# One 1 MB load per expert block into two ring slots, in place of two 512 KB loads of half rows

## The chip, the cores and the metric

The kernel runs on one core of a Trainium2 chip. The metric is device time in microseconds of one execution. Before the change, three executions took 3808.77, 3834.93 and 3835.82 us (median 3834.93).

## What is computed

The reference is one encoder layer, applied to two requests of 256 tokens each, model width 2048, all in float32. A normalised input goes through one combined projection; two kinds of attention and two gates are merged and added to the input. The second half of the layer is a product-key expert layer, and that is the part the change touches:

```
q = (h @ w_pq);  s = q . sub_keys;  top-16 of 128 x top-16 of 128, then top-16 of the sums
out[t] = sum over 8 heads x 16 chosen e:  softmax(score)[e] * gelu(u_emb[e] . h[t]) * v_emb[e]
```

There are 16384 experts, each with one row of 2048 floats (8 KB) in `u_emb` and one in `v_emb`.

## The kernel before

The kernel treats the two requests differently in the expert layer. For the first request it **gathers**: POOL issues one indirect DMA (L316) for each chosen expert column, 256 for `u_emb` and 256 for `v_emb`; each brings 128 rows of 8 KB into one of four row buffers, and DVE works on it in one "turn" (L717 a dot product, L722 a scaled accumulation into `acc`). A gather is issued as soon as the turn on its row buffer is done.

For the second request it computes **densely**: all 16384 experts in 128 blocks of 128 experts, a matrix product with the tokens, with weights that are zero for experts not chosen. It does so in two halves of 64 blocks. In each half a **U stage** computes gelu(u . h) for 64 blocks, then a **V stage** accumulates the 64 blocks of `v_emb` into all of PSUM. The stages come in the order U of half 0, V of half 0, U of half 1, V of half 1. The first 32 blocks of U of half 0 run beside the top-k work, the next 32 beside the building of the dense weights.

Every weight of the kernel, and the two expert tables too, come through one ring `w` of four slots (RING = 4), 128 partitions x 4 KB each; one slot holds a **slab** of 512 KB. A block of 128 experts is two slabs: slab 2b has columns 0 to 1023 of its rows, slab 2b+1 columns 1024 to 2047. SP issues the loads in order. Slab g may be loaded when slab g-4 has been consumed, which the semaphore `lo_ready` tells.

A slab is split into two parts for TensorE: ACT makes `w_hi` (a rounded copy), DVE makes `w_lo` = w - w_hi. Both are double buffered, so that ACT may start slab g only when PE has finished slab g-2 (`slab_done`).

- In the V stage ACT reads the slot itself (L334, in `split_hi`), DVE subtracts (L707, in `split_lo`) and raises `lo_ready`, and PE does 12 matmuls per slab (L1424). After the first slab of a block DVE also makes `c_lo` (L1141 in half 0, L1144 in half 1), and ACT makes `c_hi` (L660, L663).
- In the U stage PE transposes the slab out of the slot (L1217, `turn_slab`, 8 transposes, always one slab ahead of the products), ACT and DVE split the transposed slab from PSUM (L387, L727, the latter raises `lo_ready`), and PE multiplies (L1230, 24 matmuls).

DVE does its turns between the splits, in an order written out by hand. In a V stage 66 turns are spread over 128 slabs by

```
turns(1, (j + 1) * V_TURNS // (2 * HB) - j * V_TURNS // (2 * HB))
```

which puts the turn behind the second slab of a block (odd j) for j = 0 to 31 and 63 to 95, and between the two slabs of a block (even j) for j = 32 to 62 and 96 to 126.

Of the kernel before, what the change touches and what calls it, by code (L numbers as in the profile page):

```python
# [14 lines left out]
D = 2048  # L15
# [11 lines left out]
RING = 4  # L27
# [9 lines left out]
HALVES, HB = 2, NKEYS // 2  # L37
BODY = 8
# [39 lines left out]
def encoder(nc, x, g_mix_b, g_ffn_b, w_in, gains, w_br_a, w_br_b, w_out, w_pq, sub_keys, u_emb, v_emb,  # L78
# [5 lines left out]
    def at(name, offset, shape, dtype):  # L84
        place[name] = nc.alloc_sbuf_tensor_at(name, [P] + shape, dtype, offset=offset)
        return place[name]
# [50 lines left out]
    w = at("w", R_W, [RING, SK, CT], F32)  # L137
# [15 lines left out]
    s = at("s", R_OT, [NT, 2 * PH, NKEYS], F32)  # L153
# [33 lines left out]
    w_loaded = [S(f"w_loaded{j}") for j in range(RING)]  # L187
    hi_ready, lo_ready, slab_done = S("hi_ready"), S("lo_ready"), S("slab_done")
# [26 lines left out]
    phases, g, a = [], 0, 0  # L215
# [8 lines left out]
    table_g0 = [[g + 4 * HB * h, g + 4 * HB * h + 2 * HB] for h in range(HALVES)]  # L224
# [14 lines left out]
    def enter(eng, me, n):  # L239

        for other in done:
            if other != me and n:
                eng.wait_ge(done[other], n)

    def leave(eng, me):
        eng.drain().then_inc(done[me], 1)  # L246

    block_cm = nc.Block()
    with block_cm as block:


        @block.sync
        def _(sp):
            def load(src, slot, g_):
                if not isinstance(g_, int) or g_ >= RING:
                    sp.wait_ge(lo_ready, g_ - RING + 1)
                sp.dma_start(w[:, slot, :, :], src).then_inc(w_loaded[slot], 16)

            def stream(name, ph):
                view, col0 = w_view[name]  # L260

                def pair(i, tiles=None):
                    for c in range(2):
                        for j in range(SPC):
                            g_ = i * (2 * SPC) + (ph["g0"] + SPC * c + j)
                            n0 = i * (2 * CT) + (col0 + c * CT) if tiles is None else tiles(i, c)
                            load(view[j, :, :, bass.ds(n0, CT)], j % RING, g_)
                if name == "qkv":
                    group = lambda i, c: i * CT + c * A_GROUPS * CT
                    pair(0, group)  # L270
                    with sp.Fori(1, A_GROUPS) as i:
                        pair(i, group)
                    for i in range(A_GROUPS, QKV_CT // 2):
                        pair(i, lambda i, c: TILE_ORDER[2 * i + c] * CT)
                else:
                    pair(0)
                    with sp.Fori(1, ph["pairs"]) as i:
                        pair(i)

            sp.wait_ge(x_first, 16)  # L280
            sp.wait_ge(x_in, 16)
            for r in range(REQ):
                ph = phases[r]
                stream("qkv", ph["qkv"])
                stream("gate", ph["gate"])
                n = ph["branch"]["g0"]
                for ct in range(4):
                    for src in [bra[k] for k in range(BR_A)] + [brb[k] for k in range(BR_SLABS - BR_A)]:
                        load(src[:, :, ct * CT:(ct + 1) * CT], n % RING, n)
                        n += 1  # L290
                stream("out", ph["out"])
                stream("pq", ph["pq"])
            for h in range(HALVES):
                for table, emb in enumerate((u_emb, v_emb)):
                    blocks = emb.rearrange("(b p) d -> p b d", p=P)
                    with sp.Fori(0, HB // BODY) as i:
                        for j in range(2 * BODY):
                            sp.wait_ge(lo_ready, i * (2 * BODY) + (table_g0[h][table] + j - RING + 1))
                            sp.dma_start(w[:, j % RING, :, :].rearrange("p k c -> p (k c)").unsqueeze(1),
                                         blocks[:, bass.ds(i * BODY + (HB * h + j // 2), 1), D // 2 * (j % 2):D // 2 * (j % 2 + 1)]  # L300
                                         ).then_inc(w_loaded[j % RING], 16)

# [16 lines left out]
        def _(act):  # L321
# [6 lines left out]
                             (gain[:, :, :], gains), (mask[:, :, :], mask_c), (iota[:, :], iota_c)):  # L328
                act.dma_start(dst, src).then_inc(consts_in, 16)

            def split_hi(g_, j):
                act.wait_ge(w_loaded[j % RING], loads(g_, j))
                act.wait_ge(slab_done, g_ + 1)
                act.activation(w_hi[:, j % 2, :, :], w[:, j % RING, :, :], ACT.Copy).then_inc(hi_ready, 1)  # L334

            def loads(g_, j):

                return (g_ - (j % RING)) * (16 // RING) + 16
# [108 lines left out]
            def load_weights(q):  # L447

                act.dma_start(coefs2[:, SPANS // W_CHUNKS * q:SPANS // W_CHUNKS * (q + 1), :, :].rearrange("p s k m -> p s (k m)"),
                              weights2[SPANS // W_CHUNKS * q:SPANS // W_CHUNKS * (q + 1)].rearrange("s p c -> p s c")).then_inc(weights_in, 16)  # L450
# [23 lines left out]
            for r in range(REQ):  # L474
# [141 lines left out]
                for q in range(8):  # L616
                    act.wait_ge(s_ready, 8 * r + q + 1)
                    t, c = q // 4, q % 4
# [18 lines left out]
            for h in range(HALVES):  # L637
                enter(act, "act", n)

                def dots_out(b):  # L640
                    if b == 25:
                        act.wait_ge(dots_done, 1)
                        act.dma_start(acc[:, :, :], yr[0]).then_inc(x1_back, 16)
                        act.activation(coef[:, :, :], dots[:, :, :], ACT.Gelu).then_inc(gelu_done, 1)
                if h == 0:
                    u_with_coefs(EARLY, dots_out)
                else:
                    u_second()
                leave(act, "act"); n += 1

                enter(act, "act", n)
                g0 = table_g0[h][1]

                def blocks(i):
                    for j in range(2 * BODY):
                        split_hi(i * (2 * BODY) + (g0 + j), j)
                        if j % 2 == 0:
                            b = bass.ds(i * BODY + j // 2, 1)
                            if h == 0:
                                act.activation(c_hi[:, j // 2 % 2, :], coefs[:, b, :].rearrange("p a t -> p (a t)"),  # L660
                                               ACT.Copy).then_inc(c_hi_ready, 1)
                            else:
                                act.activation(c_hi[:, j // 2 % 2, :].rearrange("p (s m) -> p s m", m=SPAN),  # L663
                                               coefs2[:, :, b, :].rearrange("p s a m -> p s (a m)"), ACT.Copy).then_inc(c_hi_ready, 1)

                def consumed(b):
                    act.wait_ge(c_hi_ready, b)
                    act.wait_ge(c_lo_ready, b)

                if h == 0:  # L670
                    act.wait_ge(stash_stored, 16 * SPANS)
                    for i0, i1, q in ((0, 5, 1), (5, 7, 2)):
                        with act.Fori(i0, i1) as i:
                            blocks(i)
                        consumed(HB // W_CHUNKS * (q + 1))
                        load_weights(q)
                else:
                    with act.Fori(0, HB // BODY - 1) as i:
                        blocks(i)
                act.dma_start(total[h][:, :, :], yr[1]).then_inc(x1_in1, 16)  # L680
                blocks(HB // BODY - 1)
                if h == 0:
                    consumed(HB)
                    load_weights(3)
                leave(act, "act"); n += 1

                enter(act, "act", n)
                act.wait_ge(total_done, h + 1)
                act.dma_start(yr[1], total[h][:, :, :]).then_inc(y_half, 16)
                leave(act, "act"); n += 1  # L690
# [471 lines left out]
        def _(pe):  # L1162
# [48 lines left out]

            def turn_slab(g, j):

                pe.wait_ge(w_loaded[j % RING], (g - j % RING) * (16 // RING) + 16)
                pe.wait_ge(lo_ready, g - 1)
                for k in range(8):
                    ins = pe.transpose(ps[:, 2 * (j % 2) + k // 4, k % 4 * P:(k % 4 + 1) * P],  # L1217
                                       w[:, j % RING, k // 4, k % 4 * P:(k % 4 + 1) * P], ident[:, :])
                ins.then_inc(u_turned, 1)
# [53 lines left out]
            for r in range(REQ):  # L1273
# [105 lines left out]
                for q in range(8):  # L1379
                    t, c = q // 4, q % 4  # L1380
# [18 lines left out]
            for h in range(HALVES):  # L1399
# [8 lines left out]
                g0 = table_g0[h][1]  # L1408
                for k in range(8):
                    pe.matmul(ps[:, k, :], zeros[:, 0:P], zeros[:, :], start=True, stop=True)  # L1410
                with pe.Fori(0, HB // BODY) as i:
                    for j in range(2 * BODY):
                        c, b = j % 2, j // 2
# [52 lines left out]
```

## Time and profile before

| what | value |
|---|---|
| runs shown | 3808.77, 3834.93, 3835.82 us |
| the profiled execution, its own time | 3826.8 us |
| its span, first to last instruction | 3825.0 us (1.8 us lie around it) |
| granted TensorE clock, mean | 0.949 of full |
| PE / DVE / ACT / POOL busy | 88% / 79% / 37% / 18% of the span |
| loads of `u_emb` slabs, `v_emb` slabs | 256 and 256, 512 KB each, median 7.3 and 8.2 us from issue to landing |
| gathers of `u_emb`, `v_emb` rows | 256 and 256, median 7.6 and 9.8 us to landing |

All times are microseconds from the start of the span. PE is TensorE's matmul, PEld its weight load, DVE VectorE, ACT ScalarE, POOL GpSimd, SP SyncE. Queue q1 carries the loads that SP issues, q0 the gathers of POOL, q10 the transfers of ACT.

### The profile page before, as it was taken

The page shows a single profiled execution, that of the slowest core. Times are in us where ns is not written, and L with a number is a line of the kernel's source. Part 1 is how long each engine was busy: PE and PEld are TensorE (multiplying, and loading weights), DVE is VectorE, ACT ScalarE, POOL GpSimd, SP SyncE. Part 2 cuts the span into 40 slices and gives each one's busy share as a digit, 9 for nine tenths or more (in the row PEclk, how much of TensorE's full clock was granted, in tenths as well). Part 3 has the DMA queues.
Part 4 walks back from the last instruction along what each step waited for, and adds up shares of the span by engine and source line. Part 5 has one row for each costly group of instructions (what it writes and reads, how often), then busy time and mean ns, then how long its engine had stood idle before and what let it go on. Part 6 is the DMA issues. An engine that isn't in the chain of part 4 may idle for free.

```text
span 3825.0 us, 56576 instructions
## 1 busy us (share of the span) xinstructions
PE 3377.2 (88%) x21532; PEld 3042.0 (80%) x21534; DVE 3005.6 (79%) x3611; ACT 1414.4 (37%) x1966; POOL 700.9 (18%) x516
## 2 busy tenths in 40 slices
PE   8997999890898648989888899999998899999997
PEld 6875998790677538987888899987777899997776
DVE  4664445549799887898789999988887899998887
ACT  4544443440444313433433233334443233334443
POOL 0000000000222442222211112212222222223221
PEclk9999999995899869999899999999999999999998
DMA  6660655551798888999878877869999999999998
GB/s 203 195 181 18 182 178 201 175 177 55 274 345 320 306 298 325 366 359 370 307 274 290 295 261 280 290 234 374 373 372 396 376 400 407 397 408 367 374 365 313
DMA packets 297048, 1116.76 MB, mean 292 GB/s; under 512 B 25424, under 2 KB 25808, under 8 KB 227792
## 3 DMA queue, kind: packets, MB, share of 16 engines
q1 hardware_dynamic: 208640, 528.55, 40.0%
q0 software_dynamic: 73728, 536.90, 36.3%
q10 hardware_dynamic: 14544, 49.58, 3.4%
q8 instruction: 75, 1.23, 0.1%
q14 instruction: 61, 0.50, 0.0%
HBM read 1096.06 MB, written 18.87 MB: 291 GB/s over the span
## 4 chain that ended last, share of the span: by engine, by line
PE 59%; DVE 24%; DMA 10%; ACT 4%; issue 3%; DVEq 1%; ACTq 0%; SPq 0%; PEldq 0%
PE ps L1186 16%; PE ps L1182 14%; PE ps L1230 12%; PE ps L1424 8%; DVE rows L717 7%; DMA w<-v_emb 6%; PE ps L1217 4%; DVE w_lo L707 3%; DVE w_lo L727 2%; ACT w_hi L334 2%; DVE acc L722 1%; PE ps L1268 1%; DMA coefs<-weights 1%; DMA w<-w_in 1%; PE ps L1306 1%
## 5 line engine op out<-in xcount | busy, mean ns | idle before, releaser
L707 DVE TENSOR_TENSOR w_lo<-w,w_hi 128x1024 fp32r<-128x1024 f32 x752 | 917.6, 1224 | 562.6 <-ACT w_hi L334 560.0
L334 ACT ACTIVATE w_hi<-w 128x1024 fp32r<-128x1024 f32 x752 | 796.7, 1061 | 1246.4 <-PE ps L1186 377.8
L316 POOL DMA_INDIRECT rows<-u_emb,eidx x256 | 374.4, 1463 | 2072.5 <-DVE dots L717 1146.9
L722 DVE SCALAR_TENSOR_TENSOR acc<-rows,coef,acc 128x2048 f32<-128x2048 f32 x256 | 600.1, 2344 | 1.2 <-DMA rows<-v_emb,eidx 1.2
L717 DVE CUSTOM_DVE_ANT_0 rows<-rows,h 128x2048 f32<-128x2048 f32 x256 | 582.5, 2282 | 1.9 <-ACTq L246 1.9
L316 POOL DMA_INDIRECT rows<-v_emb,eidx x256 | 326.3, 1275 | 1016.5 <-DVE acc L722 985.5
L387 ACT ACTIVATE w_hi<-ps 128x1024 fp32r<-128x1024 f32 x256 | 263.0, 1028 | 481.2 <-PE ps L1217 477.0
L727 DVE TENSOR_TENSOR w_lo<-ps,w_hi 128x1024 fp32r<-128x1024 f32 x256 | 311.7, 1217 | 45.5 <-ACT w_hi L387 44.9
L1230 PE MATMUL ps<-ht_hi,w_lo 128*128 128x256 f32 x2048 | 294.3, 287 | 44.4 <-DVE w_lo L727 44.2
L1230 PE MATMUL ps<-ht_hi,w_hi 128*128 128x256 f32 x2048 | 308.6, 293 | 2.4 <-ACT w_hi L387 2.4
L1230 PEld LDWEIGHTS ps<-ht_hi,w_lo 128*128 128x128 f32 x2048 | 265.4, 193 | 52.8 <-DVE w_lo L727 52.3
L1182 PE MATMUL ps<-w_hi,ht_hi 128*128 128x512 f32 x1024 | 280.7, 397 | 21.2 <-ACT w_hi L334 21.2
L1424 PE MATMUL ps<-w_hi,c_hi 128*128 128x512 f32 x1024 | 280.3, 396 | 20.0 <-ACT c_hi L660 11.8
L1182 PE MATMUL ps<-w_lo,ht_hi 128*128 128x512 f32 x1024 | 278.7, 394 | 21.1 <-DVE w_lo L707 21.0
L1424 PE MATMUL ps<-w_hi,c_lo 128*128 128x512 f32 x1024 | 283.7, 399 | 8.3 <-DVE c_lo L1141 3.3
L1230 PE MATMUL ps<-ht_lo,w_hi 128*128 128x256 f32 x2048 | 288.3, 284 | 0.0
L1217 PE MATMUL ps<-ident,w 128*128 128x128 f32 x2048 | 271.8, 277 | 9.0 <-ACTq L246 7.1
L1182 PE MATMUL ps<-w_hi,ht_lo 128*128 128x512 f32 x1024 | 278.6, 395 | 0.0
L1424 PE MATMUL ps<-w_lo,c_hi 128*128 128x512 f32 x1024 | 276.6, 392 | 0.0
L1230 PEld LDWEIGHTS ps<-ht_lo,w_hi 128*128 128x128 f32 x2048 | 264.8, 193 | 0.0
L1230 PEld LDWEIGHTS ps<-ht_hi,w_hi 128*128 128x128 f32 x2048 | 262.3, 191 | 2.9 <-ACT w_hi L387 2.8
L1424 PEld LDWEIGHTS ps<-w_hi,c_hi 128*128 128x128 f32 x1024 | 190.9, 189 | 71.7 <-ACT c_hi L660 16.8
(179 smaller groups left out, 4423.8 us busy)
## 6 DMA issues: line engine op xcount, KB each, us to landing
w<-w_in SPq DMA_DIRECT2D x320, 512.0 KB, 3.7
w<-u_emb SPq DMA_DIRECT2D x256, 512.0 KB, 7.3
w<-v_emb SPq DMA_DIRECT2D x256, 512.0 KB, 8.2
w<-w_out SPq DMA_DIRECT2D x64, 512.0 KB, 5.8
w<-w_pq SPq DMA_DIRECT2D x64, 512.0 KB, 5.9
w<-w_br_b SPq DMA_DIRECT2D x32, 512.0 KB, 5.1
w<-w_br_a SPq DMA_DIRECT2D x16, 512.0 KB, 4.4
weights<-stash ACTq DMA_DIRECT2D x32, 256.0 KB, 5.7
```

Of the source, the lines that this page charges most:

```text
L316: pool.indirect_dma_start(rows[:, n_ % ROWS, :], None, emb, bass.IndirectOffsetOnAxis(ap=eidx[:, t, c:c + 1], axis=0)).then_inc(row_in[n_ ...
L334: act.activation(w_hi[:, j % 2, :, :], w[:, j % RING, :, :], ACT.Copy).then_inc(hi_ready, 1)
L387: act.activation(w_hi[:, j % 2, :, :], ps[:, 2 * (j % 2):2 * (j % 2) + 2, :], ACT.Copy).then_inc(hi_ready, 1)
L707: dve.tensor_tensor(w_lo[:, j % 2, :, :], w[:, j % RING, :, :], w_hi[:, j % 2, :, :].bitcast(F32), ALU.subtract).then_inc(lo_ready, 1)
L717: dve.tensor_tensor_reduce(out=row, in0=row, in1=h2[0][:, t, :], scale=1.0, scalar=0.0, op0=ALU.mult, op1=ALU.add, accum_out=dots[:, t, c: ...
L722: dve.scalar_tensor_tensor(acc[:, t, :], row, coef[:, t, c:c + 1], acc[:, t, :], ALU.mult, ALU.add).then_inc(used, 1)
L727: dve.tensor_tensor(w_lo[:, j % 2, :, :], ps[:, 2 * (j % 2):2 * (j % 2) + 2, :], w_hi[:, j % 2, :, :].bitcast(F32), ALU.subtract).then_inc ...
L1182: ins = pe.matmul(ps[:, b0 + t, :], other[:, k, t * P:(t + 1) * P], wt[:, j % 2, kk, :], start=start, stop=stop)
L1186: ins = pe.matmul(ps[:, b0 + q // 2, (q % 2) * TOK:(q % 2 + 1) * TOK], wt[:, j % 2, kk, q * P:(q + 1) * P], other[:, k, :], start=start an ...
L1217: ins = pe.transpose(ps[:, 2 * (j % 2) + k // 4, k % 4 * P:(k % 4 + 1) * P], w[:, j % RING, k // 4, k % 4 * P:(k % 4 + 1) * P], ident[:, :])
L1230: ins = pe.matmul(ps[:, 4 + par, 0:TOK], wt[:, c, k // 4, k % 4 * P:(k % 4 + 1) * P], other[:, 8 * c + k, :], start=(c == 0 and part == 0 ...
L1424: ins = pe.matmul(ps[:, 4 * t + 2 * c + k, :], cf[:, b % 2, t * P:(t + 1) * P], wt[:, j % 2, k, :], start=False, stop=True, skip_group_che ...
```

## The change

In the table stages SP issues one DMA per block: 128 rows of 8 KB into slots 0 and 1, or 2 and 3, which lie beside each other in each partition. It waits until the second of the two slots is free (`- RING + 2` for an even j), and the DMA raises only the semaphore of the first of the two slots. ACT (in the V stage) and PE (in the U stage) wait for a landing only at even j. All other stages keep their loads of 512 KB.

```diff
-                        for j in range(2 * BODY):
-                            sp.wait_ge(lo_ready, i * (2 * BODY) + (table_g0[h][table] + j - RING + 1))
-                            sp.dma_start(w[:, j % RING, :, :].rearrange("p k c -> p (k c)").unsqueeze(1),
-                                         blocks[:, bass.ds(i * BODY + (HB * h + j // 2), 1), D // 2 * (j % 2):D // 2 * (j % 2 + 1)]
-                                         ).then_inc(w_loaded[j % RING], 16)
+                        for j in range(0, 2 * BODY, 2):
+                            sp.wait_ge(lo_ready, i * (2 * BODY) + (table_g0[h][table] + j - RING + 2))
+                            sp.dma_start(w[:, j % RING:j % RING + 2, :, :].rearrange("p s k c -> p (s k c)").unsqueeze(1),
+                                         blocks[:, bass.ds(i * BODY + (HB * h + j // 2), 1), :]).then_inc(w_loaded[j % RING], 16)
...
-            def split_hi(g_, j):
-                act.wait_ge(w_loaded[j % RING], loads(g_, j))
+            def split_hi(g_, j, whole=False):
+                if not whole or j % 2 == 0:
+                    act.wait_ge(w_loaded[j % RING], loads(g_, j))
                 act.wait_ge(slab_done, g_ + 1)
...
-                        split_hi(i * (2 * BODY) + (g0 + j), j)
+                        split_hi(i * (2 * BODY) + (g0 + j), j, True)
...
             def turn_slab(g, j):
-                pe.wait_ge(w_loaded[j % RING], (g - j % RING) * (16 // RING) + 16)
+                if j % 2 == 0:
+                    pe.wait_ge(w_loaded[j % RING], (g - j % RING) * (16 // RING) + 16)
                 pe.wait_ge(lo_ready, g - 1)
```

## Rows read from the trace of the kernel before

**Rows 1.** The page's chain that ended last, by line.
```profile
PE ps L1186 16%; PE ps L1182 14%; PE ps L1230 12%; PE ps L1424 8%; DVE rows L717 7%; DMA w<-v_emb 6%; PE ps L1217 4%; DVE w_lo L707 3%; DVE w_lo L727 2%; ACT w_hi L334 2%; DVE acc L722 1%; PE ps L1268 1%; DMA coefs<-weights 1%; DMA w<-w_in 1%; PE ps L1306 1%
```

**Rows 2.** Stretches: length; PE, PEld, DVE, ACT, POOL busy; PEclk; DMA share; GB/s.
```profile
2240.00:2540.00 300.00, 296.78 (x2525) 294.81 (x2524) 288.63 (x288) 101.87 (x189) 56.85 (x35) 0.99 0.76 265
2551.00:2927.00 376.00, 358.95 (x1513) 282.82 (x1514) 316.99 (x255) 154.16 (x191) 99.48 (x64) 0.99 0.96 367
2955.00:3430.00 475.00, 463.94 (x3944) 462.94 (x3943) 428.52 (x299) 151.38 (x186) 112.32 (x117) 0.99 0.99 397
3435.00:3802.00 367.00, 357.00 (x1519) 282.98 (x1521) 316.43 (x255) 154.10 (x191) 99.22 (x62) 0.99 0.96 367
```

**Rows 3.** ACT's splits in V 0 and V 1: duration min/median/max ns, first and last start.
```profile
L334 ACT ACTIVATE w_hi<-w x128: 1041/1062/1067, 2551.1 to 2927.2; 128x1024 fp32r<-128x1024 f32 x128
...
L334 ACT ACTIVATE w_hi<-w x128: 1046/1062/1069, 3435.2 to 3802.4; 128x1024 fp32r<-128x1024 f32 x128
```

**Rows 4.** Timeline of V 1, PE: two slabs running without a wait (start, us).
```profile
3467.37 1.07 PE L1424 MATMUL ps<-w_hi,c_hi 128*128 128x512 f32 x4
...
3470.10 1.07 PE L1424 MATMUL ps<-w_hi,c_hi 128*128 128x512 f32 x4
```

**Rows 5.** Chain of waits in V 1: start us, us, what.
```profile
3465.92 1.24 DVE w_lo L707
...
3467.31 8.76 DMA w<-v_emb
...
3476.17 1.07 ACT w_hi L334
...
3477.26 1.24 DVE w_lo L707
```

**Rows 6.** Timeline of DVE in V 1, turn between the two slabs.
```profile
3573.29 1.23 DVE L707 TENSOR_TENSOR w_lo<-w,w_hi 128x1024 fp32r<-128x1024 f32 x1 [0.84 <-ACT w_hi L334]
3574.43 0.42 DVE L1144 TENSOR_TENSOR c_lo<-coefs,c_hi 128x256 fp32r<-128x256 f32 x1
3574.77 2.35 DVE L722 SCALAR_TENSOR_TENSOR acc<-rows,coef,acc 128x2048 f32<-128x2048 f32 x1
3577.03 2.35 DVE L707 TENSOR_TENSOR w_lo<-w,w_hi 128x1024 fp32r<-128x1024 f32 x2
```

**Rows 7.** Timeline of DVE in V 1, turn behind the second slab.
```profile
3458.36 1.22 DVE L707 TENSOR_TENSOR w_lo<-w,w_hi 128x1024 fp32r<-128x1024 f32 x1
...
3460.39 1.23 DVE L707 TENSOR_TENSOR w_lo<-w,w_hi 128x1024 fp32r<-128x1024 f32 x1 [0.48 <-ACT w_hi L334]
3461.54 2.34 DVE L722 SCALAR_TENSOR_TENSOR acc<-rows,coef,acc 128x2048 f32<-128x2048 f32 x1
```

**Rows 8.** DMA queues from 3450 to 3790 us: packets, MB, share of 16 engines.
```profile
q1 hardware_dynamic: 16708, 60.85, 49.3%
q0 software_dynamic: 8612, 62.75, 46.3%
q10 hardware_dynamic: 272, 2.10, 1.5%
```

**Rows 9.** Loads of half a block, no gathers (100 to 240 us), and in V 1.
```profile
DMA to landing us min/median/max: 3.5/3.6/3.8
...
DMA to landing us min/median/max: 4.2/8.1/16.1
```

**Rows 10.** Timeline of U 1: transposes of two blocks' first slabs, split of a second slab.
```profile
3204.67 1.22 DVE L727 TENSOR_TENSOR w_lo<-ps,w_hi 128x1024 fp32r<-128x1024 f32 x1 [0.26 <-ACT w_hi L387]
...
3206.28 1.04 PE L1217 MATMUL ps<-ident,w 128*128 128x128 f32 x8
...
3213.76 1.04 PE L1217 MATMUL ps<-ident,w 128*128 128x128 f32 x8
```

**Rows 11.** Late U of half 0: split of a second slab, transpose of a first.
```profile
2406.66 1.20 DVE L727 TENSOR_TENSOR w_lo<-ps,w_hi 128x1024 fp32r<-128x1024 f32 x1
...
2415.43 1.03 PE L1217 MATMUL ps<-ident,w 128*128 128x128 f32 x8
```

## The prediction

> **What bounds the kernel now.** I read the chain of waits by line first. The only transfers of note in it are the loads of `v_emb`, 6% of 3825 us [rows 1]. Loads of `u_emb` do not appear among its first lines. So I went on to the stages that read the tables, by stretch [rows 2]. In U of half 1 PE is busy 464 of 475 us and in late U of half 0 297 of 300: PE sets the pace there, although in the former the DMA engines are as good as full (share 0.99, 397 GB/s). In the two V stages PE is busy 359 of 376 and 357 of 367 us, but these sums hide short waits. What a V stage costs over its floor is read from its splits: 128 of them, first to last, take 376.1 and 367.2 us [rows 3], together 743.3 us for 127 blocks (two times 63.5). A slab that waits for nothing takes PE 3470.10 - 3467.37 = 2.73 us [rows 4], a block 5.46, so 127 blocks cost at least 693. **About 50 us, all in V, are there to be won**; today a block takes 5.85.
>
> Where do they go? The chain in V goes round the ring: DVE's split of a slab ends, SP issues the load that takes its slot, 8.76 us later it lands, ACT splits, DVE splits [rows 5]. Steps beside the transfer: 0.15 us from the split's end (3465.92 + 1.24) to the issue, 0.10 from the landing (3476.07) to ACT, 1.09 from ACT's start to DVE's. With the split of 1.24 that is 11.3 us for four slabs, against 4 x 2.73 = 10.9 of PE. **The ring is just too short for the landing times**, and so the change has to be judged by what it does to this loop.
>
> **The change, part by part.**
>
> *Issues, semaphores, waits removed.* 256 DMA issues of SP go, and 128 waits on ACT and about as many on PE. SP does nothing but issue; ACT and PE are held by the landing itself, not by a satisfied wait. I take zero; the cover is that SP waits for `lo_ready` before every load.
>
> *Work of the DMA engines.* In V 1, 340 us at 49.3% are 167.6 us per engine for 60.85 / 0.5243 = 116 half blocks, 1.445 us each; the gathers, 128 rows of 8 KB as the new load, cost 340 x 46.3% / (62.75 / 1.0486) = 2.63 us [rows 8]. Two halves are 2.89, so a block saves about 0.26 us of every engine. This is on no path by itself, as the stretch at 397 GB/s beside V's 367 shows that V does not run at the engines' limit [rows 2].
>
> *Landing of a 1 MB load.* No row shows it. A half block with no gathers beside it lands in 3.6 us [rows 9]; with 2.63 - 1.445 more engine time a whole block lands alone in **4.75 us**, the lower bound. If one gather is served ahead of it on each engine, 4.75 + 2.63 = **7.4 us**; with two ahead, 10.0. Today the half blocks of V land in 8.1 at the median, 4.5 over 3.6 [rows 9], which is about one gather (2.63) and one half block of their own queue (1.445). After the change hardly any load has one of its own ahead, since the period is longer than the engine time. I take 7.4 where a gather is issued just before the load, 4.75 and a little where not.
>
> *Look-ahead.* This is the cost. The load of a block now waits for the second slab of the block before last, and ACT or PE needs all of it for the first. Before, each slab had four slabs of time from release to use; now a block has two blocks' time less whatever lies between the use of its first slab and the release of its second. Three places:
>
> 1. V, turn between the two slabs (half of the blocks). From a landing to the next release: 0.10 + 1.09, then from the start of the first split to that of the second 3577.03 - 3573.29 = 3.74 (it holds `c_lo` and the turn of 2.35 us) [rows 6], then 1.24 + 0.15: 6.32 us. Two block periods are this plus the landing. PE's floor would need a landing within 10.92 - 6.32 = 4.60 us, less than the lower bound. The turn ends where the second split starts, and with it POOL is free to gather 1.2 us ahead of the load: landing 7.4, period (7.4 + 6.32) / 2 = **6.86 us**; without that gather (4.75 + 6.32) / 2 = 5.54.
> 2. V, turn behind the second slab (the other half). From first to second split 3460.39 - 3458.36 = 2.03 [rows 7], so the loop is 4.61 us, and a landing of 6.31 still keeps PE's floor. The load is issued 2.3 us ahead of the gather here. Floor 5.46, with 7.4 it is 6.0. I take **5.6**: near the floor, a little for the 2 MB transfers of ACT that cross V (one is q10 in [rows 8]).
> 3. U. In U 1 the split of a second slab ends at 3205.89, and the transpose of the first slab two blocks on starts at 3213.76: 7.87 us, with a period of 7.48 [rows 10]. In late U 0 it is 2415.43 - 2407.86 = 7.57 [rows 11]. 7.4 fits into both, barely; I take 0 us. If it doesn't, PE stops at once, since nothing lies between landing and transpose: with 10.0 us of landing half the excess per block, 1.07 x 64 = 68 us and 1.2 x 32 = 39 us. The early blocks of U 0 and all other stages: 0, as DVE's top-k work, or an unchanged load, sets their pace.
>
> Also DVE's turns in V come later with the blocks, so the four row buffers are asked for less often; no gather is late for that.
>
> **The sum.** V: 63.5 x 6.86 + 63.5 x 5.6 = 791.2 against 743.3: +48 us. U: 0. On the profiled execution's own 3826.8 us (span 3825.0 and 1.8 around it) that is 3875. It stands 8 us below the median of the runs shown, inside their spread.
>
> A rule that speaks for the change: the Trainium skill, "DMA: Bandwidth & Descriptors", section "Bandwidth", says to batch transfers to 1 MiB and more, and its fit there (2.0 us and bytes over 436 GB/s) would give 4.4 us for a block against two times 3.2. By it V would come down to the first rival below. The trace agrees for the lone half block (3.6 us), but the fixed part is hidden today, since three loads are under way at a time (8.1 us of landing, 2.9 us per slab).
>
> **The rivals.**
>
> *Faster: the load does not meet the gathers.* If the block lands alone, 4.75 us, as the smaller engine time would help, V runs at 63.5 x 5.54 + 63.5 x 5.46 = 698.5: -45, **3782 us**. For it: the gathers take only 46% of the engines in V [rows 8], and 0.26 us per block is given back. Against: today's median landing is 8.1, and gather and load are issued 1.2 us apart in half of the blocks. It decides at the turn between the slabs: a landing under 5.4 us there wins.
>
> *No change.* The load meets a gather half served: 6 us of landing there, period 6.16, 5.5 in the other half: 740.4, -3, **3824 us**.
>
> *Much slower: two gathers ahead.* Landing 10.0: V 63.5 x (8.16 + 7.31) = 982, +239; U +68 and +39: +346, **4173 us**. For it: in U 1 the DMA engines are as good as full [rows 2], so that gathers must queue. Against: a load has its own queue, and 8.1 us leaves no room for two gathers and its own half. A milder form, U 1 alone missing its 7.87 by 1 us, gives +32, 3907.
>
> A sentence on this one: the same page, "Queues, rings and completion order", has each DMA engine go round its queues a packet of some 9 to 17 descriptors at a time. By that rule eight rows and a semaphore are one turn, a load waits for one gather at most, and this rival falls away; the rows here neither show nor exclude it.
>
> *The change does not do what it says*: 8 KB might be cut into two packets. The q10 row has 2.10 MB, 256 rows of 8 KB, in 272 packets [rows 8], so they stay whole. No chance worth a number.
>
> **How the numbers follow.** Forecast (one gather ahead where the turn lies between): 0.5, 3840 to 3915 by itself. No change 0.27, faster 0.1, slower in U as well 0.13. The range leaves out most of the first rival and the far part of the last: 3795 to 3950. Over 1%, about what a measurement of this kernel can tell, is below 3797 or above 3873 against the median; the forecast lies at that edge, and its upper part with the last rival makes slower 0.5, same 0.4, faster 0.1.
>
> **What would show it.** Landings of `v_emb` blocks: 7 to 8 us where the turn lies between the slabs, shorter elsewhere. In V, groups of blocks with the turn between at 6.5 to 7 us and the others at 5.4 to 5.7; ACT's waits on `v_emb` only at first slabs, and PE waiting for `w_hi`. U 1 at 7.48 us per block. In the queue rows, q1 at half the packets and less share. It is wrong if the landings stay under 5.5 us or over 9, if PE waits in U for `u_emb`, or if both kinds of blocks in V change alike.

## The result and the profile after

The changed kernel takes 3914.81 us (median of 4 runs, 3912.47 to 3918.94) against 3827.55 for the kernel before (median of 4): ratio 1.0237, 95% interval 1.0216 to 1.0259. It is **slower by 2.4%, some 87 us**. The profiled execution took 3912.47 us, span 3910.7, 85.7 us over the span of before. The forecast was 3875, range 3795 to 3950.

Where the time went is read from the first and last split of each stage, as in [rows 3]; V 0 and U 1 stand for the V stage of half 0 and the U stage of half 1. The kernel after, ACT's splits in V 0, V 1 and U 1 (duration min/median/max ns, first and last start):

```profile
L334 ACT ACTIVATE w_hi<-w x128: 1041/1061/1068, 2553.3 to 2949.4; 128x1024 fp32r<-128x1024 f32 x128
...
L334 ACT ACTIVATE w_hi<-w x128: 1040/1061/1067, 3498.4 to 3887.0; 128x1024 fp32r<-128x1024 f32 x128
...
L387 ACT ACTIVATE w_hi<-ps x128: 1023/1028/1034, 2963.3 to 3491.4; 128x1024 fp32r<-128x1024 f32 x128
```

and U 1 of the kernel before:

```profile
L387 ACT ACTIVATE w_hi<-ps x128: 1023/1030/1031, 2940.7 to 3428.2; 128x1024 fp32r<-128x1024 f32 x128
```

V 0 takes 396.1 us (376.1 before), V 1 388.6 (367.2): +41.4 together. U 1 takes 528.1 (487.5): +40.6. Late U of half 0 grows by about 4 us; the rest is the same within 2. So the loss has two halves, one in V, one in U 1.

In the page's chain by line of the kernel after, which answers [rows 1], the loads of `u_emb` now stand beside those of `v_emb`:

```profile
PE ps L1186 16%; PE ps L1182 13%; DMA w<-v_emb 8%; DMA w<-u_emb 7%; DVE rows L717 7%; PE ps L1231 6%; PE ps L1425 5%; DVE w_lo L707 4%; DVE w_lo L727 3%; PE ps L1218 3%; ACT w_hi L334 2%; DVE acc L722 2%; PE ps L1269 1%; ACT w_hi L387 1%; DMA w<-w_out 1%
```

The loop of U 1 in the chain of waits (start us, us, what), kernel after:

```profile
3205.11 9.36 DMA w<-u_emb
...
3214.52 1.09 PE ps L1218 x8
3215.61 2.87 PE ps L1231 x24
3218.48 0.89 PE ps L1218 x8
...
3219.39 1.04 ACT w_hi L387
...
3220.45 1.23 DVE w_lo L727
...
3221.86 10.55 DMA w<-u_emb
```

That is the loop of the prediction, piece by piece: from landing (3214.48) to the next issue (3221.86) 7.4 us, plus a landing of 9.36 makes 16.75 us for two blocks, where PE needs 14.96. And the queues and landings, in V 1 (3500 to 3880 us, to be read against [rows 8, 9]) and, in the last row, U 1 (3030 to 3490); columns of an issue row are count, KB each, median us to landing:

```profile
q1 hardware_dynamic: 8795, 64.02, 45.9%
q0 software_dynamic: 8996, 65.57, 43.8%
...
w<-v_emb SPq DMA_DIRECT2D x61, 1024.0 KB, 6.9
...
w<-u_emb SPq DMA_DIRECT2D x54, 1024.0 KB, 9.0
```

The packets of q1 are 144 per MB where they were 288. Per block a load costs each engine 380 x 45.9% / 61.05 = 2.86 us here, against two times 1.445 before: the 0.26 us that I hoped to save did not show in this share.

The two kinds of blocks in V, kernel after, 3500 to 3590 us (turn behind the second slab) and then 3600 to 3690 (turn between the slabs):

```profile
w<-v_emb SPq DMA_DIRECT2D x15, 1024.0 KB, 7.1
...
w<-v_emb SPq DMA_DIRECT2D x14, 1024.0 KB, 5.0
```

This is the reverse of the forecast: the blocks that I took to meet a gather land in 5.0 us at the median, the others in 7.1. The queues show why. Between the slabs, POOL starts a gather at 3617.10 and SP issues a load at 3618.14 (both rows stand further down); behind the second slab, POOL starts one at 3510.89 and SP issues a load at 3513.97. What the queues moved (packets, MB, share of 16 engines) from 3619 to 3622 us, from 3622 to 3624.5, then from 3514 to 3516.5 and from 3517 to 3520:

```profile
q1 hardware_dynamic: 112, 0.92, 89.8%
...
q0 software_dynamic: 117, 0.96, 90.4%
...
q0 software_dynamic: 118, 0.91, 90.1%
...
q1 hardware_dynamic: 120, 0.88, 72.2%
```

The load's bytes (q1) start about 1 us after SP's issue where nothing is ahead of them. The gather's bytes (q0) start some 3 us after POOL's start behind the second slab, and some 5 us after it between the slabs. So the gather that POOL starts 1 us ahead of a load moves behind it, and the one started 3 us ahead moves just as the load is issued. Why the two delays differ, no run here shows.

### The profile page after: what moved, and what is told of

Its sections match the earlier page's. It is cut to its first block, busy times and chain, and to the rows that moved or that the text cites. A ratio compares the mean times of both kernels' runs of the same rounds, so it can differ in the third digit from the quotient of the medians.

```text
span 3910.7 us, 55418 instructions
## 1 busy us (share of the span) xinstructions
PE 3395.1 (87%) x21532; PEld 3036.7 (78%) x21534; DVE 3008.2 (77%) x3611; ACT 1410.1 (36%) x1966; POOL 683.7 (17%) x516
## 4 chain that ended last, share of the span: by engine, by line
PE 46%; DVE 27%; DMA 18%; ACT 5%; issue 3%; DVEq 1%; ACTq 0%; SPq 0%; PEldq 0%
PE ps L1186 16%; PE ps L1182 13%; DMA w<-v_emb 8%; DMA w<-u_emb 7%; DVE rows L717 7%; PE ps L1231 6%; PE ps L1425 5%; DVE w_lo L707 4%; DVE w_lo L727 3%; PE ps L1218 3%; ACT w_hi L334 2%; DVE acc L722 2%; PE ps L1269 1%; ACT w_hi L387 1%; DMA w<-w_out 1%
## 5 line engine op out<-in xcount | busy, mean ns | idle before, releaser
L315 POOL DMA_INDIRECT rows<-v_emb,eidx x256 | 309.5, 1209 | 1120.3 <-DVE acc L722 1085.2
L1218 PEld LDWEIGHTS ps<-ident,w 128*128 128x128 f32 x2048 | 230.5, 142 | 85.6 <-DMA w<-u_emb 76.2
```

The lines of the kernel that those rows point to most:

```text
L315: pool.indirect_dma_start(rows[:, n_ % ROWS, :], None, emb, bass.IndirectOffsetOnAxis(ap=eidx[:, t, c:c + 1], axis=0)).then_inc(row_in[n_ ...
```

## The experiments

The stage times in the text are from first to last split, as above; they are of the profiled execution, which can stand up to 16 us off the median that is given for the kernel. Ratios are to the runs of the kernel before that were made with each group of kernels, with the 95% interval behind them.

**Release and wait apart.** The change makes SP release later, makes the first slab wait for the whole block, and makes one DMA of two. The first three kernels keep two DMAs of half rows.

```diff
 late_release: the wait of SP
-                            sp.wait_ge(lo_ready, ... + j - RING + 1))
+                            if j % 2 == 0:
+                                sp.wait_ge(lo_ready, ... + j - RING + 2))
```

> Half rows in two DMAs as before, each with its own landing, but both issued only when the second of the two slots is free (the later release alone). Theory (look-ahead): the first half lands about 1.3 us sooner than a whole block, so V comes to 5.5 to 5.8 us a block and U of half 1 stays at 7.48: 0 to +25 us on the kernel before. Rival A (the 1 MB transfer itself, by its size, makes the loss): 0, as here no transfer is larger. Rival B (only the moment of release counts): about the whole +87 us.

Measured: 3887.01 us, ratio 1.0177 (1.0144 to 1.0210). U 1 stays at 491.6 us, as the theory has it, but V is 806.9 us (743.3 before), more than in the changed kernel:

```profile
L335 ACT ACTIVATE w_hi<-w x128: 1040/1062/1067, 2555.2 to 2960.8; 128x1024 fp32r<-128x1024 f32 x128
...
L335 ACT ACTIVATE w_hi<-w x128: 1045/1061/1067, 3473.8 to 3875.1; 128x1024 fp32r<-128x1024 f32 x128
```

The expected 0 to +25 us is missed by far: it is +71, nearer to rival B's +87. The later release by itself costs V 64 us, with transfers as small as before.

```diff
 whole_wait: ACT, and likewise PE in turn_slab
                 act.wait_ge(w_loaded[j % RING], loads(g_, j))
+                if whole and j % 2 == 0:
+                    act.wait_ge(w_loaded[(j + 1) % RING], loads(g_ + 1, j + 1))
```

> Loads as before, two DMAs of half rows, each issued when its own slot is free, but ACT (V) and PE (U) wait at the first slab of a block for both halves. Theory: the second half is released when the change's block is, and lands with less of its own queue ahead, so the loop is as long as after the change less about 1 us: +20 to +60 us, most of it in V and some in U of half 1. Rival A (size of the transfer): 0. Rival B (release alone): 0 to +10.

Measured: 3914.93 us, ratio 1.0250 (1.0215 to 1.0284); V 808.5, U 1 499.3. More than I expected (+99 us, not +20 to +60) and as much as the change itself, with no transfer over 512 KB. Here the moment of release is as before, so rival B is out. And a loss of this size needs no larger transfer; whether the larger one adds to it is for the next kernel to tell.

The third kernel, late_whole, has both edits together.

> Both together with two DMAs of half rows: late release and a wait for both halves. It differs from the changed kernel only in the number of DMAs and the length of their rows. Theory: as slow as the changed kernel, +80 to +105 us. Rival A (size of the transfer): well under that, +30 or less.

Measured: 4062.56 us, ratio 1.0648 (1.0609 to 1.0687); V 877.9, U 1 566.5. **With the same look-ahead, two DMAs are 148 us slower than one** (4062.56 - 3914.81, medians taken at different times; 0.041 of the ratio). "As slow as the changed kernel" is missed, and rival A, the size of the transfer, is out: the 1 MB transfer is a gain inside this change. Some of the 148 us may be TensorE's clock: the mean granted clock in V 0, U 1 and V 1 was 0.96, 0.95 and 0.95 of full here and 0.97, 0.99 and 0.99 in the changed kernel. What part it has was not measured apart. The chain of waits of this kernel in V 1, at a second half:

```profile
3639.01 1.24 DVE w_lo L710
...
3640.41 0.33 SPq L300
...
3640.93 8.35 DMA w<-v_emb
...
3649.44 1.07 ACT w_hi L337
```

The second half is issued 0.52 us behind the first and lands 8.35 us later, so this block is there 8.9 us after its first issue. Over the 64 blocks of V 1 the median is 8.1; a whole block in one DMA takes 6.9 in V 1 of the changed kernel. That a gather gets in between the two halves would explain it. The Trainium skill, "DMA: Bandwidth & Descriptors", section "Queues, rings and completion order", has the engines go round their queues by packets of several descriptors, which would give a gather just that place. The trace agrees as far as queues show it: q1 moves 0.89 MB from 3643.5 to 3646.5 us, and then, up to 3649, 0.17 MB beside the next gather's 0.89. The order on a single engine is not shown.

**U given back its look-ahead.** The changed kernel, where SP waits in U for PE's transposes and not for DVE's split:

```diff
+                        if table == 0 and not (first and j < RING):
+                            sp.wait_ge(u_turned, i * (2 * BODY) + (2 * HB * h + j - RING + 2))
+                        else:
+                            sp.wait_ge(lo_ready, ...)
```

> The changed kernel, but in the U stages SP waits for PE's transposes of the second slab and not for DVE's split of it, which is some 2.5 us later. DMAs as in the changed kernel. Theory: the 9.0 us landing fits into the longer look-ahead, U of half 1 goes back to 480 to 490 us, the total is about 40 us below the changed kernel: 3870 to 3885 us. Rival A or a shortage of the DMA engines in U: U of half 1 stays over 510 us, total 3905 or more.

Measured: 3876.66 us, ratio 1.0158 (1.0123 to 1.0194), 38 us under the changed kernel. U 1 goes from 2958.6 to 3440.4, 481.8 us, with landings as long as before; its splits, and its loads from 3000 to 3440 us:

```profile
L395 ACT ACTIVATE w_hi<-ps x128: 1023/1028/1036, 2958.6 to 3440.4; 128x1024 fp32r<-128x1024 f32 x128
```

```profile
w<-u_emb SPq DMA_DIRECT2D x57, 1024.0 KB, 8.9
```

The landing did not change, the release did, and the 40 us of U 1 are gone. **With the landings as they are, the loss in U is the look-ahead alone.** A shortage of the engines is excluded, as the same bytes go through in less time. V, where SP waits as in the changed kernel, is 11 us longer here than in the changed kernel (796.0 against 784.7); why, no run shows.

**The place of the turn in V.** The forecast's reading set against the trace's.

```diff
 after_behind
-                    turns(1, (j + 1) * V_TURNS // (2 * HB) - j * V_TURNS // (2 * HB))
+                    turns(1, (j % 2) * (2 if j in (1, HB + 1) else 1))
 after_between
+                    turns(1, (1 - j % 2) * (2 if j in (0, HB) else 1))
```

> The changed kernel with every turn of the V stages behind the second slab of its block. My prediction's reading (gather ahead of the load where the turn lies between the slabs): blocks of 5.6 us, V about 711 us for both stages. The reading of the trace after (the gather issued some 3.5 us ahead of the load is the one that the load waits for): landings stay at 7 us, blocks of 5.9 to 6.1, V 760 to 775, the total within 20 us of the changed kernel.

Measured: 3923.33 us, ratio 1.0273 (1.0252 to 1.0294); V 781.3 us; the landings in V 1 at the median:

```profile
w<-v_emb SPq DMA_DIRECT2D x61, 1024.0 KB, 7.1
```

My prediction's 711 us are out; the landings are those of the other reading, V is 6 us above its range.

> The changed kernel with every turn of the V stages between the two slabs of its block. My prediction's reading: blocks of 6.86 us, V 870 us, total 85 us above the changed kernel. The reading of the trace after: the load gets in ahead of the gather issued 1 us before it, lands in about 5 us, blocks of 5.6 to 6.3: V 720 to 790, total within 40 us of the changed kernel.

Measured: 3922.65 us, ratio 1.0262 (1.0213 to 1.0312); V 793.3 us, 3 over the range of the second reading; landings in V 1:

```profile
w<-v_emb SPq DMA_DIRECT2D x61, 1024.0 KB, 5.0
```

870 us is out as well. **Both orders are about equally slow, for different reasons**, and the trace of the changed kernel shows the second one. Issues of SP in its stretch with the turn between (start us, us):

```profile
3618.14 0.33 SPq L299 DMA_DIRECT2D w<-v_emb  x1
...
3623.01 0.33 SPq L299 DMA_DIRECT2D w<-v_emb  x1
...
3629.24 0.33 SPq L299 DMA_DIRECT2D w<-v_emb  x1
...
3636.40 0.33 SPq L299 DMA_DIRECT2D w<-v_emb  x1
```

and the chain of waits there, with POOL's gathers of that place (timeline) behind it:

```profile
3623.01 7.06 DMA w<-v_emb
...
3641.25 8.20 DMA w<-v_emb
```

```profile
3617.10 1.68 POOL L315 DMA_INDIRECT rows<-v_emb,eidx  x1 [5.17 <-DVE acc L722]
3621.97 1.68 POOL L315 DMA_INDIRECT rows<-v_emb,eidx  x1 [3.19 <-DVE acc L722]
3628.20 1.68 POOL L315 DMA_INDIRECT rows<-v_emb,eidx  x1 [4.56 <-DVE acc L722]
3635.35 1.68 POOL L315 DMA_INDIRECT rows<-v_emb,eidx  x1 [5.47 <-DVE acc L722]
```

The loads of 3618.14, 3629.24 and 3636.40 land in 4.8 to 4.9 us, although POOL starts a gather 1.0 us ahead of each: the load's bytes go first. But a load issued only 4.87 us behind the last one (3623.01, and 3641.25 behind 3636.40) takes 7 to 8 us. So a load that lands early makes the next be issued early, and that one meets the gather of the block before: the bytes of the gather of 3617.10 move from 3622 to 3624.5, when the load of 3623.01 has been issued. From 3623.01 to 3641.25 the periods of 6.2, 7.2 and 4.9 us come out at 6.1 in the mean, no better than the other order's (7.1 + 4.6) / 2 = 5.9.

**The gather out of the way.** With the turn behind the second slab the loop leaves 6.3 us for a landing, and alone a block should land in 4.75. But its gather is issued 3 us ahead of the load (POOL 3510.89, SP 3513.97 in the trace after). What if it were held back until the load is out? In all of these kernels the turns lie behind the second slab and POOL waits once more:

```diff
                     pool.wait_ge(used, n_ + 1)
+                    if n_ - ROWS in v_block:
+                        h, q = v_block[n_ - ROWS]
+                        if q + 1 < HB:
+                            pool.wait_ge(lo_ready, table_g0[h][1] + 2 * (q + 1) + 2)
```

Here `v_block` tells in which stage and block of V turn n lies; the kernel called best has U's release of after_turned too.

> 1 MB loads; in U released by PE's transposes; in V every turn behind the second slab, and POOL issues the gather only when the second slab of the next block is split, so right behind the next load and not 3.5 us ahead of it. No work left out. Theory (a gather ahead of the load sets the landing): landings in V of 4.8 to 5.5 us, V at PE's floor, 5.46 to 5.55 a block or 695 to 710 us for both stages, U at 7.48: total 3765 to 3790 us, under both kernels. Rival (V is held by the DMA engines' total work or by the look-ahead whatever the order): landings of 7 us, V 760 or more, total 3860 or more.

Measured: 3824.23 us, ratio 0.9999 (0.9980 to 1.0018). V is 743.3, not 710. By DVE's splits, about half of the groups of eight blocks take 43.9 to 44.6 us, 5.49 to 5.58 a block, which is the floor; the others take 46 to 51. The theory's 3765 to 3790 is missed by some 35 us. Against after_turned it is 52 us, all of it in V, and the rival's 3860 is out.

> The kernel before (loads of half rows) with the same order in V: turns behind the second slab, gathers issued right behind the split of the next block's second slab. Theory: a half block still can have one gather ahead, but with four slabs of look-ahead V comes near to its floor as well, 700 to 725 us for both stages, total 3775 to 3805. Rival (only the 1 MB load gains by the order, since two halves give the gather a turn between them): V 740, total within 10 us of the kernel before.

Measured: 3823.12 us, ratio 1.0004 (0.9987 to 1.0021); V 737.8. Half blocks come to the same place, within 1 us of best. The theory's 3775 to 3805 is missed, and the rival's numbers came out: with half rows this order is worth nothing over the kernel before.

Part of what was left stood in the groups with the double turn (66 turns for 64 blocks; the first and the fifth group of eight blocks of each V take 49 to 51 us in best), where two gathers are issued together:

```diff
-G_TURNS, U_TURNS, V_TURNS = 32, (4, 120), 66
+G_TURNS, U_TURNS, V_TURNS = 32, (4, 124), 64
...
+                    turns(1, j % 2)
```

> As the run named best, with exactly one turn in each block of V (64 and not 66; the four others go to U of half 1, 124 and not 120): no block of V has two gathers issued together. No work left out. Theory: the two groups of eight blocks in each V that hold the double turn come down from about 50 to 44 us; both V stages together 715 to 725 us, total 3795 to 3810, some 15 to 25 us under the kernel before. Rival (those groups are long for another reason, the 2 MB transfers of ACT or the start of the stage): total within 8 us of best.

Measured: 3804.31 us (12 runs), ratio **0.9956** (0.9934 to 0.9978). V 365.4 and 355.0, 720.4 us:

```profile
L352 ACT ACTIVATE w_hi<-w x128: 1040/1062/1067, 2552.1 to 2917.5; 128x1024 fp32r<-128x1024 f32 x128
...
L352 ACT ACTIVATE w_hi<-w x128: 1040/1062/1067, 3418.3 to 3773.3; 128x1024 fp32r<-128x1024 f32 x128
```

The groups of the double turn come down to 43.9 to 46.3 us. The sixth group of V 0 and the last of each V stay long (49.2, 50.3 and 47.5); what holds them was not tested. Loads and gathers of this kernel in V 1 (3425 to 3770 us), and its chain from 3600 to 3625 us, which knows PE alone:

```profile
w<-v_emb SPq DMA_DIRECT2D x61, 1024.0 KB, 4.9
...
rows<-v_emb,eidx POOLq DMA_INDIRECT x60, 6.9
```

```profile
by line: PE ps L1443 101.5%
```

POOL and SP in its timeline, the gather now behind the load of 3604.14, released by the same split:

```profile
3602.74 1.23 DVE L725 TENSOR_TENSOR w_lo<-w,w_hi 128x1024 fp32r<-128x1024 f32 x1 [0.53 <-ACT w_hi L352]
...
3604.14 5.81 SPq L301 DMA_DIRECT2D w<-v_emb  x2
...
3604.74 2.30 POOL L333 DMA_INDIRECT rows<-v_emb,eidx  x1 [3.19 <-DVE w_lo L725]
```

> The kernel before (loads of half rows, released as before) with the order of best2: one turn per block of V, behind the second slab, gathers issued behind the split of the next block's second slab. If the 1 MB load has a gain of its own once nothing is ahead of it, this is slower than best2 by 5 us or more; if order alone decides, the two are within 5 us of each other, 3795 to 3810.

Measured: 3804.40 us (12 runs), ratio 0.9955 (0.9939 to 0.9971); V 718.8; half blocks land in V 1 in

```profile
w<-v_emb SPq DMA_DIRECT2D x122, 512.0 KB, 6.2
```

**Both beat the kernel before by 0.4%, and they are equal**: the order and number of gathers and turns in V are worth some 18 us, the 1 MB load, with its earlier release in U, nothing on top. With half rows the held gather alone gave nothing (before_paced), the single turn per block came with the 18 us; that turn without the held gather was not run, in either kernel.

**Without the gathers.**

```diff
+                    if n_ >= ROWS:
+                        continue
                     pool.wait_ge(used, n_ + 1)
...
-                dve.wait_ge(row_in[n_ % ROWS], 16 * (n_ // ROWS + 1))
+                if n_ < ROWS:
+                    dve.wait_ge(row_in[n_ % ROWS], 16)
...
-                    dve.tensor_tensor_reduce(out=row, in0=row, in1=h2[0][:, t, :],
+                    dve.tensor_tensor_reduce(out=row, in0=h2[0][:, t, :], in1=h2[0][:, t, :],
```

> The changed kernel without the gathers from the fifth on (left out: 508 of 512; DVE's turns stay, on whatever the row buffers hold, and the dot product reads the token's row twice). Theory: a block lands alone in 4.75 us, V at 5.46 to 5.6 us a block or 695 to 712 us for both stages, U of half 1 at 7.48, 478 to 490 us. If the look-ahead alone, without the gathers, were too short: V over 740, U over 500.

> The kernel before without the gathers from the fifth on, the same part left out. Theory: half blocks land in 3.6 us, V 693 to 705 us for both stages, U of half 1 478 to 490 us, the total within 12 us of the changed kernel without gathers. If the loss of the change were in the loads themselves, the two would differ by 40 us or more.

Measured, one run each: 3769.15 us for the changed kernel and 3754.69 for the one before, 14 us apart where it was 87. V is 713.7 and 696.6, U 1 474.6 and 474.1. The loads of the changed kernel, then of the one before:

```profile
w<-u_emb SPq DMA_DIRECT2D x128, 1024.0 KB, 4.8
w<-v_emb SPq DMA_DIRECT2D x128, 1024.0 KB, 4.8
```

```profile
w<-u_emb SPq DMA_DIRECT2D x256, 512.0 KB, 3.7
w<-v_emb SPq DMA_DIRECT2D x256, 512.0 KB, 4.3
```

Both expectations hold but for some microseconds (V of the changed kernel 1.7 over its range, U 1 4 under, the difference of totals 2.5 over; half blocks of `v_emb` land in 4.3 and not 3.6). Without the gathers the change costs 14 us, all in V, where it cost 87; **the gathers turn the shorter look-ahead into the loss.**

## Why the prediction was right, and where not

*That V would lose by the shorter look-ahead: right.* +48 forecast, +41 measured. The lone landing of 4.75 us, worked out from a half block and two shares (its terms add up to 4.79), is 4.8 without gathers. The loop of 6.32 us stands in the trace (landing 3622.92, issue 3629.24); that of 4.61 is 4.1 to 6.1 there, 4.5 at the median. The estimate of 4.4 us by the Trainium skill rests on a fit that its page "DMA: Bandwidth & Descriptors" has in another section than I named, "Anatomy of one DMA — SWDGE (gpsimd) path", and gives for DMAs that GpSimd issues. The measured 4.8 decides.

*Which blocks lose: wrong, and that the sum for V came out is luck, two errors against each other.* The step "landing 7.4 us where the turn lies between the slabs, 4.75 and a little where not" had it the wrong way round. A gather that POOL starts 1 us ahead of a load is overtaken by it; one started 3 us ahead is not; behind the second slab that is the gather of the block before, and I had not counted it. Where I had 6.86 and 5.6 us a block, the changed kernel has about 6.3 and 6.1 by DVE's splits (5.9 and 5.8 before). The order of issue, which I read from the rows, is not the order of service: the gather's bytes come 3 to 5 us after POOL's start, the load's 1 us after SP's.

*U: 0 was the mis-sized term, and the total missed by it: 3914.81 against 3875.* The range of 3795 to 3950 held it only because it was wide. I took 7.4 us of landing against a use 7.87 us off. It is 9.0 at the median, which by the prediction's own loop is (9.0 + 7.09) / 2 = 8.05 us a block, +36 us against 40.6 measured. I named this form of the last rival (U 1 alone, +32) and gave it too little. 7.4 was one gather ahead of the load; U 1 has nearly twice the gathers per block of V, and 9.0 - 4.8 = 4.2 us are 1.6 of them at 2.63. The rule of the Trainium skill ("DMA: Bandwidth & Descriptors", section "Queues, rings and completion order") by which I let two gathers fall away, one packet of each queue in turn, did not bound the landing here: 9.0 is over 7.4. Whether it holds on each engine and the rest is the spread of 16 engines that all have to be done, these runs do not tell. Two of the prediction's own signs of being wrong came true: PE waits in U for `u_emb`, and both kinds of blocks in V change nearly alike (0.4 and 0.3 us).

*Work of the engines, issues and semaphores at zero: right in effect.* With the gathers out of the way the 1 MB load gives nothing that two halves don't (best2 and before_paced2). Under the same look-ahead it does beat two halves, by 148 us. My list of parts had no term for that, since I costed the size only as engine time. *The rival "faster"* took landings under 5.4 us between the slabs as the sign that it wins. They came, 5.0 at the median, and it did not win: the loads that have them are followed by one that has 7 to 8.

What stays open: the split of best's 52 us over after_turned between the turn's place and the held gather was not measured apart in that kernel; in the changed kernel the place alone is worth nothing (after_behind). Nor is the order on a single DMA engine shown, only what each queue moved and when it landed.

## What to carry to other kernels

Before making two loads of a ring into one, write the loop down: landing, plus everything between the use of the first part and the release of the last, against as many periods as the ring holds. Half as many, twice as large transfers make the grain of the ring twice as coarse and take one slab of look-ahead; that costs nothing only where the landing, with whatever else the queues carry, still fits. When it doesn't, an earlier release (PE's transposes in place of DVE's split: 38 us) or another place for the turn and another moment for the competing transfer (52 us together) gives it back. The small loads, given the same order, end at the same time (3804.40 against 3804.31 us), so the order is what to look at first.

## What the hardware showed that I had not expected

- A gather started by POOL 1.0 us ahead of a 1 MB load of SP does not delay it (4.8 us), as its bytes move some 5 us after its start; one started 3 us ahead does (7.1 us).
- Two DMAs of 512 KB issued 0.52 us apart bring their block in 8.1 us at the median beside the gathers (late_whole, V 1), one of 1 MB in 6.9, and one alone in 4.8: beside other traffic the number of transfers counted here, not the bytes alone.
- U 1 with its release moved runs at 481.8 us with landings of 8.9 us as it did at 528.1 with 9.0: a long landing was no loss as long as the ring did not run out.
